# Six bf16 weight slots and other float32 landing places in the first block, and 23 of 95 weight chunks written to the bf16 copy in the second block

**Profiler page.** One profiled execution on the slowest core, in us unless ns is written; L12 is line 12 of the kernel. 1 busy time (PEld: TensorE's weight loads), 2 busy tenths in 40 slices (PEclk: granted clock), 3 DMA queues, 4 the chain that ended last, 5 costly groups with the idle time before them and its releaser, 6 DMA issues.

```text
span 3253.4 us, 52730 instructions; the slowest of 8 cores (3235.2 to 3253.4 us)
## 1 busy us (share of the span) xinstructions
PE 3013.9 (93%) x16161; PEld 1410.2 (43%) x16448; DVE 1915.8 (59%) x3161; ACT 1452.2 (45%) x2233; POOL 1123.4 (35%) x1220
## 2 busy tenths in 40 slices
PE   4787776899999999999999999999999999999887
PEld 2343332344444444444444444444444444444443
DVE  3442354664677548754676647755576646774485
ACT  4575355554353525445263524534253543534151
POOL 4133211064323523165232634154330643233141
PEclk9899888999999999999999999999999999999999
DMA  9899797955655558455674568545574556554543
GB/s 283 250 320 316 256 304 248 318 187 194 185 162 175 183 188 230 150 196 167 200 204 152 180 200 201 169 164 167 201 221 155 182 195 186 166 175 138 174 134 123
DMA packets 197408, 650.48 MB, mean 200 GB/s; under 512 B 21648, under 2 KB 58512, under 8 KB 184976
## 3 DMA queue, kind: packets, MB, share of 16 engines
q1 hardware_dynamic: 172320, 570.50, 55.6%
q0 software_dynamic: 24816, 76.59, 7.2%
HBM read 528.29 MB, written 85.46 MB: 189 GB/s over the span
## 4 chain that ended last, share of the span: by engine, by line
PE 75%; DMA 10%; ACT 4%; DVE 4%; issue 3%; POOL 2%; SPq 2%; DVEq 0%; ACTq 0%; POOLq 0%
PE PS L456 37%; PE PS L543 11%; PE PS L754 7%; PE PS L667 6%; DMA weights_bf<-WR 4%; PE PS L682 3%; DMA WR<-weights 3%; PE PS L717 3%; DMA WR<-weights_bf 1%; PE PS L595 1%; ACT WR L786 1%; DMA RET<-weights 1%; PE PS L576 1%; SPq L1704 1%; PE PS L591 1%
## 5 line engine op out<-in xcount | busy, mean ns | idle before, releaser
L456 PE MATMUL PS<-BA,WR 128*128 128x512 bf16 x3260 | 740.3, 384 | 37.6 <-DVE WR L1145 29.3
L456 PE MATMUL PS<-BB,WR 128*128 128x512 bf16 x3020 | 693.2, 383 | 27.7 <-DMA WR<-weights_bf 20.4
L1095 DVE SCALAR_TENSOR_TENSOR FR<-PS,PAR,FR 128x511 f32<-128x511 f32 x704 | 508.2, 746 | 71.7 <-ACT ZHT L1050 35.7
L456 PEld LDWEIGHTS PS<-BA,WR 128*128 128x128 bf16 x3328 | 328.0, 99 | 438.3 <-issue 56.2
L456 PEld LDWEIGHTS PS<-BB,WR 128*128 128x128 bf16 x3072 | 300.1, 99 | 382.7 <-issue 39.9
L543 PE MATMUL PS<-WR,BB 128*128 128x512 bf16 x1992 | 449.4, 381 | 12.9 <-ACT WR L786 7.0
L1505 POOL TENSOR_TENSOR RET<-FR 128x512 bf16<-128x512 f32 x176 | 224.0, 1272 | 497.8 <-ACT FR L1037 497.8
L1047 ACT ACTIVATE FR<-PS,PAR 128x512 f32<-128x512 f32 x352 | 272.8, 778 | 238.7 <-PE PS L456 214.7
L1505 POOL TENSOR_TENSOR RET<-XFS 128x512 bf16<-128x512 f32 x128 | 160.1, 1270 | 496.5 <-DVE XFS L1092 494.7
L543 PEld LDWEIGHTS PS<-WR,BB 128*128 128x128 bf16 x2048 | 199.4, 98 | 249.9 <-issue 17.7
L754 PE MATMUL PS<-WR,RET 128*128 128x512 bf16 x1290 | 286.5, 379 | 11.3 <-ACT WR L786 5.0
(11 more groups left out here) (147 smaller groups left out, 3755.8 us busy)
## 6 DMA issues: line engine op xcount, KB each, us to landing
WR<-weights_bf SPq DMA_DIRECT2D x651, 512.0 KB, 4.5
weights_bf<-WR SPq DMA_DIRECT2D x95, 512.0 KB, 15.5
WR<-weights SPq DMA_DIRECT2D x26, 1024.0 KB, 15.0
Y<-weights SPq DMA_DIRECT2D x22, 1024.0 KB, 15.6
RET<-weights SPq DMA_DIRECT2D x20, 1024.0 KB, 15.4
RET<-UM SPq DMA_DIRECT2D x128, 135.0 KB, 6.1
XFS<-UM SPq DMA_DIRECT2D x128, 135.0 KB, 5.7
h_kept<-T POOLq DMA_DIRECT2D x32, 512.0 KB, 5.8
```

The costliest lines, as they stand in the source:

```text
L456: ins = pe.matmul(out, lhsT=W[:, kt, cols], rhs=X[:, kt, :], start=kt == 0, stop=kt == 7)
L1095: return dve.scalar_tensor_tensor(out=out, in0=in0, scalar=scalar, in1=in1, op0=op0, op1=op1)
```

**Old kernel.**

| | us |
|---|---|
| measured time, median | 3260.62 |
| measured time, lowest | 3252.77 |
| the profiled execution's own time | 3254.97 |
| its span (slowest core) | 3253.4 |
| its cores | 3235.2 to 3253.4 |
| TensorE busy in the span | 3013.9 (93%) |
| VectorE busy | 1915.8 (59%) |
| ScalarE busy | 1452.2 (45%) |
| GpSimd busy | 1123.4 (35%) |

**Task.**

```python
h = layer_norm(x, ln0_g, ln0_b)
z = h @ w_in[i]                                       # 1024 -> 10240
cv, cg, q, k, v, g, ga, gb = jnp.split(z, SPLIT_IDX, axis=-1)
u = causal_depthwise_conv(cv * jax.nn.sigmoid(cg), conv_dw_w[i], conv_dw_b[i])   # width 31
u = jax.nn.silu(layer_norm(u, conv_ln_g[i], conv_ln_b[i]))
y_conv = u @ w_conv_o[i] + b_conv_o[i]
...                                                   # rotary, 4 heads
r = chunk_retention(q, k, v, log_gamma)
r = head_group_norm(r, ret_gn_g[i]).reshape(bsz, seq, RET_V)
y_ret = (jax.nn.silu(g) * r) @ w_ret_o[i]
mix = jax.nn.sigmoid(ga + b_gate[i, 0]) * y_conv + jax.nn.sigmoid(gb + b_gate[i, 1]) * y_ret
h = layer_norm(DEEPNORM_ALPHA * h + mix @ w_out[i], ln1_g[i], ln1_b[i])
a = causal_depthwise_conv(h @ w_ffn_up[i], ffn_dw_w[i], ffn_dw_b[i])             # width 3
a_gate, a_val = jnp.split(a, 2, axis=-1)
f = (jax.nn.silu(a_gate) * a_val) @ w_ffn_down[i]     # hidden 2816
e = (p[i] @ w_ple[i]) * jax.nn.sigmoid(h @ w_ple_gate[i] + b_ple_gate[i])
h = layer_norm(DEEPNORM_ALPHA * h + f + e, ln2_g[i], ln2_b[i])
```

**Patch.** The first block takes six bf16 slots in turn, as the later blocks do, and the landing place `w` is gone; the order of the landing places is rewritten, with `t0` and `t1` (in `T`) and `ra` and `rb` used earlier. 23 chunks (`LATER`: ten in the heads and gates, six in the retention output and `wo`, one of `pg` and six in FFN down) are cast in the first block and not written back. In the second block they are loaded as float32 and cast once more, and written back then. In the third block and after all is read from the bf16 copy as before.

At the start, all of the first block's x is waited for before the first weight chunk is issued, and x is normalised by VectorE in two operations straight into bf16 while GpSimd makes the float32 h later. The 32 shifted copies of the first convolution are issued by GpSimd instead of SyncE. The first block's `YB` and `SQ` move from `FR` to `T`. What is left out of the diff below are the same casts under their new numbers (each `if b == 0: cast(i)` of ScalarE became `cast(b, i)`, which does nothing where the chunk is not to be cast in that block) and the removed lines of the old start.

```diff
         UR = [URA, URB]
         A2 = FR[:].rearrange("p (s a) t -> p s a t", s=4)
         FRB = FR[:].rearrange("p a t -> p (a t)").bitcast(BF16)
-        YB = FRB[:, 0:4096].rearrange("p (f t) -> p f t", f=8)
-        SQ = FRB[:, 4096:8192].rearrange("p (f t) -> p f t", f=8)
+        TH = T[:].rearrange("p t c -> p (t c)").bitcast(BF16)
+        YBS = [FRB[:, 0:4096].rearrange("p (f t) -> p f t", f=8), TH[:, 0:4096].rearrange("p (f t) -> p f t", f=8)]
+        SQS = [FRB[:, 4096:8192].rearrange("p (f t) -> p f t", f=8), TH[:, 4096:8192].rearrange("p (f t) -> p f t", f=8)]
         REGION = {
-            "w": WR[:, 4:6, :].rearrange("p s c -> p (s c)").bitcast(F32),
+            "t0": T[:, 0:2, :].rearrange("p t c -> p (t c)"), "t1": T[:, 2:4, :].rearrange("p t c -> p (t c)"),
             "s": SF[:, 2:4, :, :].rearrange("p h d e -> p (h d e)"),
             "r0": RET[:, 0:4096].bitcast(F32), "r1": RET[:, 4096:8192].bitcast(F32),
             "ra": RET[:, 11264:15360].bitcast(F32), "rb": RET[:, 15360:19456].bitcast(F32),
             "f0": FR[:, 0:4, :].rearrange("p a t -> p (a t)"), "f1": FR[:, 4:8, :].rearrange("p a t -> p (a t)"),
             "y0": Y32[:, 0:4, :].rearrange("p a t -> p (a t)"), "y1": Y32[:, 4:8, :].rearrange("p a t -> p (a t)"),
             "u": UM[:, 0:4096].bitcast(F32), "x": XFS[:, 0:4096].bitcast(F32)}
-        STAGE = ("w s y0 y1 r0 r1 w s r0 r1 w s r0 r1 w s r0 f0 f1 r1 w s y0 y1 f0 f1 w y0 y1 f0 f1 w "
-                 "y0 y1 f0 f1 w u f0 f1 w u f0 f1 w u w ra rb w ra rb w ra rb w "
-                 "w y0 y1 w y0 y1 w y0 y1 w y0 y1 w y0 y1 w y0 y1 w y0 y1 w "
-                 "w u ra rb x w u ra rb x w u ra rb x w u").split()
+        STAGE = ("s y0 y1 r0 r1 ra rb s y0 y1 r0 r1 s y0 f0 f1 r0 r1 s t0 t1 r1 y0 y1 f0 f1 s r1 y0 y1 f0 f1 "
+                 "y0 y1 f0 f1 u f0 f1 u f0 f1 u f0 f1 u ra rb u ra rb ra rb ra rb ra "
+                 "rb ra y0 y1 y0 y1 y0 y1 y0 y1 y0 y1 y0 y1 y0 y1 y0 y1 y0 y1 y0 y1 "
+                 "y0 y1 u ra rb x u ra rb x u ra rb x u ra rb").split()
         assert len(STAGE) == NW
+        LATER = [i for i in range(14, 44) if i % 3 == 2] + [i for i in range(44, 56) if i % 2 == 0] + [i for i in range(81, 95) if i % 2 == 1]
+        JOBS = [(0, i) for i in range(NW)] + [(1, i) for i in LATER]
+        AGAIN = [("f0 f1 y0 y1".split() if i < 36 else "f0 f1".split() if i < 46 else "ra rb".split() if i < 56 else
+                  "y0 y1".split() if i < 80 else "u ra rb x".split()) for i in LATER]
+        for k, regions in enumerate(AGAIN):
+            STAGE.append(regions[sum(1 for r in AGAIN[:k] if r == regions) % len(regions)])
+        assert len(STAGE) == len(JOBS)
         CWB = FRB.rearrange("p (n c) -> p n c", c=32)
         PL = ST[:, 0, :].bitcast(BF16).rearrange("p (t c) -> p t c", t=4)
...
 
-        def by_dve(i):
-            return WALL[i][0] == "uv"
-
-        def cast_done(i):
-            n = sum(1 for k in range(i + 1) if by_dve(k) == by_dve(i))
-            return (dve_cast if by_dve(i) else act_cast), n
-
-        def kept(i):
-            n = staged[i]
-            return w_kept[wslot[n]], 16 * sum(1 for k in range(i + 1) if wslot[staged[k]] == wslot[n])
+        def by_dve(k):
+            return JOBS[k][0] == 0 and WALL[JOBS[k][1]][0] == "uv"
+
+        def cast_done(k):
+            n = sum(1 for j in range(k + 1) if by_dve(j) == by_dve(k))
+            return (dve_cast if by_dve(k) else act_cast), n
+
+        def written_back(k):
+            return JOBS[k][0] == 1 or JOBS[k][1] not in LATER
+
+        def kept(k):
+            s = wslot[staged[k]]
+            return w_kept[s], 16 * sum(1 for j in range(k + 1) if written_back(j) and wslot[staged[j]] == s)
+
+        def kept_by(i):
+            return JOBS.index((1, i)) if i in LATER else i
 
         block = st.enter_context(nc.Block())
...
 
             def chunk(b, name, kt, last):
                 n = len(wq)
-                first_pass = len(staged) < NW
-                if first_pass:
-                    s = order.popleft()
-                    if name != ("ple",):
-                        order.append(s)
-                    if name == ("pg", 1, 1):
-                        order.append(wslot[staged[WIDX[("ple",)]]])
-                else:
-                    s = (n - staged[-1] - 1) % NSLOT
+                s = n % NSLOT
                 wq.append((b, name))
                 wlast.append(last)
                 wslot.append(s)
                 wprev.append(owner.get(s))
                 owner[s] = n
-                if first_pass and len(staged) < NW and WALL[len(staged)] == name:
+                k = len(staged)
+                if k < len(JOBS) and WALL[JOBS[k][1]] == name and JOBS[k][0] == (k >= NW) and (k < NW or b == 1):
                     wturn.append(None)
                     staged.append(n)
-                    pe.wait_ge(*cast_done(len(staged) - 1))
+                    pe.wait_ge(*cast_done(k))
                 else:
                     loads[s] += 1
...
-                act.wait_ge(*stage_full(i))
-                slot_free(act, staged[i])
-                act.activation(out=WR[:, wslot[staged[i]], :], in_=stage_of(i), func=AF.Copy).then_inc(act_cast, 1)
+            def cast(b, i):
+                if (b, i) not in JOBS:
+                    return
+                k = JOBS.index((b, i))
+                assert not by_dve(k)
+                act.wait_ge(*stage_full(k))
+                slot_free(act, staged[k])
+                act.activation(out=WR[:, wslot[staged[k]], :], in_=stage_of(k), func=AF.Copy).then_inc(act_cast, 1)
 
             def normalise(kind, b, tt):
...
-                    if b == 1:
-                        cast(87 + f)
+                    if f < 6:
+                        cast(b - 1, 89 + f)
...
                 act.activation(out=FC[:, m % 4, :], in_=bank(key)[:], func=AF.Tanh, scale=0.5, bias=BGH[:, m:m + 1]).then_inc(P.free_sem(key), 1)
 
             act.preload_act_table_set("silu_and_others")
-            normalise(0, 0, 0)
-            normalise(0, 0, 1)
-            cast(0)
-            normalise(0, 0, 2)
-            normalise(0, 0, 3)
-            cast(1)
-            cast(2)
+            cast(0, 0)
+            cast(0, 1)
+            cast(0, 2)
             for tt in range(4):
                 xt_out(0, tt)
-            cast(3)
+            cast(0, 3)
+            cast(0, 4)
+            cast(0, 5)
...
                             ga_tanh(b, 0)
                             ga_tanh(b, 1)
-                            if b == 0:
-                                cast(36)
+                            cast(b, 38)
                         state_mid(b, h - 1)
...
+                                cast(b, 14 + 6 * h + tt)
                             v_out(b, h, tt)
                         else:
                             ga_tanh(b, 4 + tt)
-                            if b == 0:
-                                cast(39 + tt)
+                            cast(b, 41 + tt)
...
-                            if b == 0 and tt < 2:
-                                cast(14 + 6 * h + tt)
+                            if tt < 2:
+                                cast(b, 16 + 6 * h + tt)
                         kz_out(b, h)
...
@@ -1107,13 +1107,16 @@
                     dve.wait_ge(x_here[tt], 16 * b)
                 stats(0, b, tt)
 
-            def h0_make(tt):
-                dve.wait_ge(l_norm[0], tt + 1)
+            def x0_gain(tt):
                 dve.wait_ge(*gv_at("g0", 0))
+                dve.wait_ge(l_var[0], tt + 1)
+                step(stt(T[:, tt, :], T[:, tt, :], lnc(0, tt, 12), GV[:], ALU.subtract, ALU.mult))
+
+            def x0_cast(tt):
+                settle()
                 dve.wait_ge(*bv_at("b0", 0))
-                step(tt2(T[:, tt, :], T[:, tt, :], GV[:], ALU.mult))
-                settle()
-                tt2(T[:, tt, :], T[:, tt, :], BV[:], ALU.add).then_inc(h0_made, 1)
+                dve.wait_ge(l_rs[0], tt + 1)
+                stt(XB[:, tt, :], T[:, tt, :], lnc(0, tt, 14), BV[:], ALU.mult, ALU.add).then_inc(xb_made, 1)
 
             def x_cast(b, tt):
                 dve.wait_ge(*h_at(b, tt))
...
             step(tt2(ID4[:], ID4[:], IDB[:, 64:96], ALU.add))
             settle()
             tt2(ID4[:], ID4[:], IDB[:, 96:128], ALU.add).then_inc(id4_made, 1)
-            h0_make(0)
-            h0_make(1)
-            for tt in range(4):
-                x_cast(0, tt)
+            x_stats(0, 0)
+            x_stats(0, 1)
+            x0_gain(0)
+            x_stats(0, 2)
+            x0_cast(0)
+            x0_gain(1)
+            x_stats(0, 3)
+            x0_cast(1)
+            x0_gain(2)
+            x0_gain(3)
+            x0_cast(2)
+            x0_cast(3)
             u_halo(0)
             for f in range(8):
                 conv_val(0, f)
...
             for tt in range(4):
                 rstd(0, 0, tt)
-            for tt in range(2, 4):
-                h_make(0, tt)
```

(157 more changed lines are left out.)

46 lines of the change are left out of this document (19 added, 27 removed).

**Effect.** The kernel needs nearly the same time, 0.31% more.

| | before | changed |
|---|---|---|
| measured times, us (5 and 4 executions) | 3252.77 to 3260.62 | 3266.26 to 3270.12 |
| the profiled execution's span, us | 3253.4 | 3264.5 |
| end of the first block (last FFN-down matmul starts), us | 627.8 | 587.6 |
| second block (from there to its own last one), us | 379.7 | 429.0 |
| the other six blocks, us | 2236.2 | 2234.9 |

The ratio of the times is 1.0031, 95% interval 1.0019 to 1.0044: no gain, and a little slower. The last three lines of the table are medians of the eight cores, from the profile: the first block is 40 us shorter, the second 49 us longer, the rest is the same.

A forecast was written before the change was run, and what follows sets the result against it. It took DMA transfers to bound the first block and TensorE to bound the kernel from 700 us on. Gains of 62 us less losses of 17 gave 45 us, from about 3255 to 3210 us, between 3168 and 3256.

The forecast's parts named there:

- 12 MB that are not written: First block: 23 write-backs of 0.52 MB each taken out, 12 MB at 322 GB/s, 37 us of transfers saved.
- two more bf16 slots: First block: six slots in place of four, so casts wait less for earlier write-backs; another 15 us off.
- the shorter way of x: Start of the first block: shortens a first wait of 28.6 us, of which 10 us counted as gain.
- the FFN-up chunks: First block's FFN up: writes kept, two landing places in place of three; a loss of 7 us.
- the copies that GpSimd issues: First block: GpSimd must issue 32 copies after making h; a loss of 3 us.
- a third of the chunks as unwritten: First block: a third of the six slots was taken to have no write to wait for, within the 15 us term.
- 24 MB more: Second block: 23 chunks bring 1.57 MB in place of 0.52, 75 us at 322 GB/s, fitting into idle DMA time.
- idle 42%: From 700 us on: DMA engines busy only 58%, the idle rest taken to hold the second block's added transfers.
- casts that come late: Second block: some casts of the 23 chunks come late; a loss of 7 us.
- The prediction's strongest rival: Second block: SyncE's cast waits hold up loads, 4 us per chunk; first block stays limited; 3280 us, no chance of its own.

**Why the prediction was wrong.**

The prediction was 3210 us, 45 us less than before, as the sum of a first block 52 us shorter and a second block 7 us longer. The kernel came out 0.31% slower: the first block was 40 us shorter, the second 49 us longer. A change within 2% had been given a chance of 0.63, and that came, but not by this sum.

- **The first block.** Forecast: 37 us for 12 MB that are not written, 15 us for two more bf16 slots, 10 us for the shorter way of x, less 7 us for the FFN-up chunks, which get two landing places in place of three, and 3 us for the copies that GpSimd issues. Measured: 40 us shorter (587.6 in place of 627.8 us). With all 95 chunks written back at once and the rest of the change kept it ended at 613.7, 607.5 and 602.4 us in three runs, so 15 to 26 us go to the unwritten bytes and 14 to 25 us to the rest. The mechanism was right and the sum 12 us too large. Three of its terms came out otherwise. The start gave nothing: TensorE's first weight matmul began only 4.4 us earlier (35.4 in place of 39.8 us, core 6), though its first wait for x fell from 28.3 to 17.2 us, and the first convolution ended at 118.0 us in place of 108.4, since it waited 24.6 us for its first copies, in place of 6.5. And the FFN up with two landing places did not get longer: from the last `wo` matmul to the next convolution it took 148 us in place of 152 (core 6). The prediction also took a third of the chunks as unwritten; 23 of 95 is a quarter.
- **The second block, the step that failed.** Forecast: 24 MB more, 75 us of transfers, which fit into the DMA engines' idle 42%, and 7 us for casts that come late. Measured: 49 us (429.0 in place of 379.7), which ate the whole gain. This term of 7 us is the one that was mis-sized, by 42 us. That the transfers fit was right: with the 23 chunks loaded as float32 and cast in this block, but asked for earlier and not written, it took 385.8 us, 4 us more than with bf16 loads only. The idle share answered whether the bytes fit, not when they are asked for.
- **The main cause is the order of SyncE's queue.** The queue held, for each of the 23 chunks, a wait for the chunk's cast, then its write-back, and then the next loads. It stood 215 us in 23 such waits in the second block (core 6), and TensorE, which had waited 4.6 us in this block before, waited 44 us, 29 of them for ordinary bf16 loads that were issued too late. With the write-backs moved three chunks back in the queue and nothing else altered, the second block fell to 401.7 us. A further 12 to 14 us were the float32 loads, issued in the chunk's own place with too little lead for landing and cast, so that ScalarE stood at the casts: issued two to three chunks earlier, with nothing written, they let the block fall from 399.7 to 385.8 us. With both orders mended, and all bytes, writes and casts of the change kept, the second block took 388 to 391 us, and the kernel took 3223.0 us where, on the same cores, the changed one took 3263.2 and the one before 3256.4. So the order of the queue cost 40 of the 49 us; the bytes, writes and casts account for at most the 6 to 9 us that are left above 382.1, the block's length with bf16 loads only. With the order mended the change gains 33 of the forecast 45 us.
- **The clock added to it.** In the changed second block the granted clock was 0.96 on the mean, in place of 1.00, and TensorE was busy for 385.0 us in place of 372.5 with the same matmuls (core 6): 12 of the 52 us of that core are matmuls that took longer, in stretches around the waits where the clock was granted at its lower level, 1.2 GHz, in place of 2.4 (it was 0.50 from 768.5 to 775 us; TensorE had stood idle from 763.9 to 769.4 us). With both orders mended TensorE was busy for 377.5 us at 0.99 (core 0), so most of this went with the waits.
- **The way to the other side was named, and sized wrongly.** The prediction's strongest rival was this very wait in SyncE's queue, at 4 us for each of the 23 chunks. All of the second block's 49 us make 2.1 us a chunk, and the 27 us of this wait alone 1.2. The rival's time, 3280 us, does not follow from its own price: 92 us in place of 7 give 3295 us, even with the first block's full gain. The sum held only 7 us for all late casts together. It weighed the idle DMA share of the block and didn't follow the queue chunk by chunk: in a block where TensorE is busy 372.5 of 379 us, there is hardly any slack to take up a load that comes late.

The Trainium skill's page "DMA: Bandwidth & Descriptors" (section "Anatomy of one DMA — SWDGE (gpsimd) path") says that the DMA engines do not wait on semaphores: any wait happens on the sequencer that issues, before dispatch. The traces agree, on SyncE's queue: the loads behind a wait for a cast were issued only when it ended, 215 us of it, while the DMA engines were busy 67% of the second block.

What stays open: why the first convolution's copies landed late. GpSimd issued the first 16 of them from 59.8 to 68.5 us, and TensorE could start at 90.7 us; before, SyncE issued them from 58.5 to 75.8 us, and TensorE started at 81.8 (core 6). When the first was issued, SyncE had seven transfers of 6.5 MB under way, among them the 2 MB of the convolution weights, in place of six of 4 MB before, when those 2 MB were issued at 95.2 us, behind the copies. This points to the other traffic, not to the issuing engine; it was read from the trace, no run tried it, and it costs about 10 us inside the first block.

**What to carry to other kernels.**

Where one queue issues loads and stores in program order, a store that waits for a compute step takes the lead away from every load behind it: put the store behind the loads that the next steps need, as late as its buffer allows. Before you move bytes into a stage with idle DMA engines, read that stage's queue, not only its bandwidth: what it waits for, and how far ahead of TensorE it runs. A chunk that needs landing and a cast wants its load issued earlier than one that can be used as it lands.

**What the runs showed of the hardware.**

In a block in which TensorE is busy 375 of 382 us and the DMA engines 0.61 of the time, 12 MB of loads more, asked for early, cost 4 us with their casts (385.8 beside 382.1 us), and 24 MB, half of it writes, 6 to 9 us (388 to 391 us): in these runs traffic alone hardly slowed TensorE. Of the 32 copies of 135 KB in the first block (core 6), GpSimd issued the first 16 in 8.7 us and SyncE before in 17.3 us. From GpSimd the first 16 landed in 14.5 us in the median and the second 16 in 4.4 us; from SyncE before, in 8.9 and 8.6 us. So the issuing engine alone does not set the time to landing.
